# High weight block times both row halves in one 512-column matmul: feed-forward up and gate tiles, late expert up tiles

## The diff under test

The high and low rows now lie in one buffer, so that one matmul reads both as 512 columns: the high weight block times HTH goes to columns 0 to 255 of the bank, times HTL to columns 256 to 511. The low weight block times HTH still adds into columns 0 to 255. VectorE adds the two halves of the bank with a `tensor_reduce` whose innermost axis is the half, and writes 128x256 to SBUF; SiLU and GELU then work in SBUF, and the bank is free after VectorE's read. It holds for all 44 gate and up tiles of each of the four feed-forwards (their first two keep separate matmuls into the two halves) and for expert tiles 64 to 127 of both expert layers.

```diff
@@ -375,7 +375,8 @@
             return ctx.enter_context(nc.sbuf_tensor(name, [128, cols], dt))
 
         self.x = sbuf("X", 2048)[:, :].rearrange("p (t n) -> p t n", t=2)
-        self.ht = [sbuf(n, 2048, F32R)[:, :].rearrange("p (k t) -> p k t", k=8) for n in ("HTH", "HTL")]
+        self.both = sbuf("HT", 4096, F32R)[:, :].rearrange("p (h k t) -> p h k t", h=2, k=8)
+        self.ht = [self.both[:, h, :, :] for h in range(2)]
         with ExitStack() as shared:
             ring = shared.enter_context(nc.sbuf_tensor("RING", [128, NR * 1024], F32))
         low, hi = sbuf("LOW", NR * 1024, F32R), sbuf("HI", NHL * 1024, F32R)
@@ -774,7 +775,7 @@
                     *c.dve.at((s, "htl", k)))
 
 
-def project_two(pe, c, s, tiles):
+def project_two(pe, c, s, tiles, at=0):
 
     places = [c.tile(*x) for x in tiles]
     ps = [open_bank(pe, c, *x) for x in tiles]
@@ -786,12 +787,13 @@
             pe.matmul(o[:, 0:256], hi[:, k * 128:k * 128 + 128], c.ht[0][:, k, :], start=turn == 0, stop=False)
         pe.wait_ge(*c.by("lo", n))
         for k in range(8):
-            pe.matmul(o[:, 0:256], lo[:, k * 128:k * 128 + 128], c.ht[0][:, k, :], start=False, stop=False)
+            pe.matmul(o[:, 0:256], lo[:, k * 128:k * 128 + 128], c.ht[0][:, k, :], start=False, stop=at > 0 and k == 7)
     for (n, hi, lo), o, x in zip(places, ps, tiles):
         for k in range(8):
             if n == places[0][0]:
                 pe.wait_ge(*c.by(s, "htl", k))
-            m = pe.matmul(o[:, 0:256], hi[:, k * 128:k * 128 + 128], c.ht[1][:, k, :], start=False, stop=k == 7)
+            m = pe.matmul(o[:, at:at + 256], hi[:, k * 128:k * 128 + 128], c.ht[1][:, k, :], start=at > 0 and k == 0,
+                          stop=k == 7)
         m.then_inc(*c.pe.at(("used", n), ("product", *x)))
 
 
@@ -806,6 +808,26 @@
             m = pe.matmul(ps[:, 0:256], w[:, k * 128:k * 128 + 128], c.ht[h][:, k, :], start=i == 0 and k == 0,
                           stop=i == 2 and k == 7)
     m.then_inc(*c.pe.at(("used", n), ("product", name, j)))
+
+
+def project_halves(pe, c, name, j):
+
+    n, hi, lo = c.tile(name, j)
+    ps = open_bank(pe, c, name, j)
+    pe.wait_ge(*c.by("hi", n))
+    for k in range(8):
+        pe.matmul(ps, hi[:, k * 128:k * 128 + 128], c.both[:, :, k, :], start=k == 0, stop=False)
+    pe.wait_ge(*c.by("lo", n))
+    for k in range(8):
+        m = pe.matmul(ps[:, 0:256], lo[:, k * 128:k * 128 + 128], c.ht[0][:, k, :], start=False, stop=k == 7)
+    m.then_inc(*c.pe.at(("used", n), ("product", name, j)))
+
+
+def halves_vector(dve, c, name, j, dst, event):
+
+    dve.wait_ge(*c.by("product", name, j))
+    ps = c.psum(name, j).rearrange("p (h t) -> p t h", h=2)
+    dve.tensor_reduce(dst, ps, AX.X, ALU.add).then_inc(*c.dve.at(event, ("free", name, j)))
 
 
 def last_slots(pe, c, name, ks, lhs, ready):
@@ -2034,7 +2056,7 @@
         peer_down_tensor(pe, c, f, j, j)
     for j in range(64, 130):
         if j < 128:
-            peer_up_tensor(pe, c, f, j, ())
+            project_halves(pe, c, f.u, j)
         if 66 <= j < 128:
             peer_down_tensor(pe, c, f, j - 2)
             modulation_tensor(pe, c, (f.v, j - 2))
@@ -2058,11 +2080,11 @@
 
 
 def peer_up_scalar(act, c, f, j):
+    if j >= 64:
+        act.wait_ge(*c.by(f.s, "up", j))
+        act.activation(f.act_of(c, j), f.act_of(c, j), ACT.Gelu_apprx_tanh).then_inc(*c.act.at((f.s, "gelu", j)))
+        return
     act.wait_ge(*c.by("product", f.u, j))
-    if j >= 68:
-        act.wait_ge(*c.by(f.s, "weighed_lo", j - 4))
-    elif j >= 64:
-        act.wait_ge(*c.by(f.s, "weighed", 63))
     act.activation(f.act_of(c, j), c.psum(f.u, j)[:, 0:256], ACT.Gelu_apprx_tanh).then_inc(
         *c.act.at((f.s, "gelu", j), ("free", f.u, j)))
 
@@ -2312,6 +2334,9 @@
             feed(dve, c, "dve", f.v, j - 2)
         if 65 <= j < 129:
             peer_rest_vector(dve, c, f, j - 1)
+        if j < 128:
+            dve.wait_ge(*c.by(s, *(("weighed_lo", j - 4) if j >= 68 else ("weighed", 63))))
+            halves_vector(dve, c, f.u, j, f.act_of(c, j), (s, "up", j))
         if j >= 66:
             modulation_vector(dve, c, (f.v, j - 2))
     modulation_vector(dve, c, ("end", s))
@@ -2336,6 +2361,7 @@
         self.g, self.u, self.d = (f"f{x}{s[3]}{s[4]}" for x in "gud")
         self.hidden = [c.arena[s, n][:, :].rearrange("p (c t) -> p c t", c=22) for n in "hl"]
         self.sg = [c.at(s, T00 + 256 * n, 256) for n in range(2)]
+        self.su = c.at(s, T00 + 512, 256)
         self.scale = c.const(f"fn{'1' if s[3] == 'A' else '2'}_{s[4]}")
 
 
@@ -2343,10 +2369,10 @@
     f = Ffn(c, s)
     norm_tensor(pe, c, s)
     begin_stage(pe, c, s)
-    project_two(pe, c, s, [(f.g, 0), (f.u, 0)])
+    project_two(pe, c, s, [(f.g, 0), (f.u, 0)], 256)
     for j in range(1, 22):
-        project(pe, c, f.g, j)
-        project(pe, c, f.u, j)
+        project_halves(pe, c, f.g, j)
+        project_halves(pe, c, f.u, j)
     for k in range(20):
         output_slot(pe, c, f.d, k, k == 0, False, [f.hidden[0][:, k, :], f.hidden[1][:, k, :]],
                     (c.by(s, "hidden_hi", k), c.by(s, "hidden_lo", k)))
@@ -2364,11 +2390,8 @@
         ssd_loads(act, c, f"ssd{f.l}")
     for j in range(22):
         feed(act, c, "act", f.g, j)
-        act.wait_ge(*c.by("product", f.g, j))
-        if j >= 2:
-            act.wait_ge(*c.by(s, "hidden_lo", j - 2))
-        act.activation(f.sg[j % 2], c.psum(f.g, j)[:, 0:256], ACT.Silu).then_inc(
-            *c.act.at((s, "silu", j), ("free", f.g, j)))
+        act.wait_ge(*c.by(s, "gate", j))
+        act.activation(f.sg[j % 2], f.sg[j % 2], ACT.Silu).then_inc(*c.act.at((s, "silu", j)))
         feed(act, c, "act", f.u, j)
         act.wait_ge(*c.by(s, "gated", j))
         act.activation(f.hidden[0][:, j, :], f.sg[j % 2], ACT.Copy).then_inc(*c.act.at((s, "hidden_hi", j)))
@@ -2383,11 +2406,14 @@
     begin_stage(dve, c, s)
     for j in range(22):
         feed(dve, c, "dve", f.g, j)
+        if j >= 2:
+            dve.wait_ge(*c.by(s, "hidden_lo", j - 2))
+        halves_vector(dve, c, f.g, j, f.sg[j % 2], (s, "gate", j))
         feed(dve, c, "dve", f.u, j)
-        dve.wait_ge(*c.by("product", f.u, j))
+        halves_vector(dve, c, f.u, j, f.su, (s, "up", j))
+        dve.wait_ge(*c.by(s, "up", j))
         dve.wait_ge(*c.by(s, "silu", j))
-        dve.tensor_tensor(f.sg[j % 2], c.psum(f.u, j)[:, 0:256], f.sg[j % 2], ALU.mult).then_inc(
-            *c.dve.at((s, "gated", j), ("free", f.u, j)))
+        dve.tensor_tensor(f.sg[j % 2], f.su, f.sg[j % 2], ALU.mult).then_inc(*c.dve.at((s, "gated", j)))
         dve.wait_ge(*c.by(s, "hidden_hi", j))
         dve.tensor_tensor(f.hidden[1][:, j, :], f.sg[j % 2], f.hidden[0][:, j, :].bitcast(F32), ALU.subtract).then_inc(
             *c.dve.at((s, "hidden_lo", j)))
```

## What the kernel has to compute

```python
def swiglu(x, w_gate, w_up, w_down):           # 1024 -> 2816 -> 1024
    return (jax.nn.silu(x @ w_gate) * (x @ w_up)) @ w_down

def peer_ffn(h, w_q, sub_keys, u, v):
...
        ue = u[eid]
        ve = v[eid]
        a = jax.nn.gelu(jnp.einsum('td,thkd->thk', xc, ue)).astype(jnp.float32)
        return jnp.einsum('thk,thkd->td', (g * a).astype(ve.dtype), ve)
```

## Baseline

| what | kernel before |
|---|---|
| timed executions, median of 3 | 3339.4 us |
| span of the profiled execution (its own time, first to last instruction) | 3335.1 us |
| TensorE matmul | 3218.4 us, 97% of the span, 22739 instructions |
| TensorE weight load | 2871.8 us, 86% |
| VectorE | 2410.0 us, 72%, 4140 instructions |
| ScalarE | 1665.9 us, 50% |
| GpSimd | 503.8 us, 15% |
| mean granted TensorE clock | 0.989 |

### Its profile

The page is one execution under the profiler, slowest core; times in us unless marked ns, Lnnn a source line. Parts: engine busy times, 40 slices in busy tenths (PEclk is TensorE's granted clock), DMA queues, the critical chain, the costliest instruction groups (busy, mean ns, idle before and its releaser), DMA issues.

```text
span 3335.1 us, 57375 instructions
## 1 busy us (share of the span) xinstructions
PE 3218.4 (97%) x22739; PEld 2871.8 (86%) x22739; DVE 2410.0 (72%) x4140; ACT 1665.9 (50%) x2679; POOL 503.8 (15%) x363
## 2 busy tenths in 40 slices
PE   6999999999999889999999999999999999999999
PEld 6789887889898669987789999989879999888798
DVE  7879999777667559899966556558775555687754
ACT  3454555444454464455544445446554444565543
POOL 1169100000000258600000000001240000022300
PEclk9899999999999999999999999999999999999999
DMA  8445455577766225545566665555345555544355
GB/s 330 159 134 183 130 158 167 189 252 240 244 213 243 83 65 165 158 134 169 170 195 219 190 187 170 184 182 169 114 132 172 184 179 184 173 149 138 124 183 168
DMA packets 160537, 582.27 MB, mean 175 GB/s; under 512 B 18449, under 2 KB 20241, under 8 KB 160145
## 3 DMA queue, kind: packets, MB, share of 16 engines
q1 hardware_dynamic: 156528, 569.69, 53.4%
q10 hardware_dynamic: 3168, 8.35, 0.7%
q0 software_dynamic: 576, 0.57, 0.1%
HBM read 576.96 MB, written 1.05 MB: 173 GB/s over the span
## 4 chain that ended last, share of the span: by engine, by line
PE 83%; DVE 10%; DMA 2%; ACT 2%; issue 2%; POOL 1%; ACTq 0%; DVEq 0%; POOLq 0%
PE P L806 22%; PE P L1997 20%; PE P L1974 19%; PE P L857 11%; PE P L1960 2%; DVE LOW L521 1%; DVE ssd_a L2790 1%; PE P L786 1%; DMA RING<-in_pv 1%; DMA RING<-in_pu 1%; PE P L824 1%; PE P L882 1%; ACT HI L508 1%; PE P L1053 1%; PE P L789 1%
## 5 line engine op out<-in xcount | busy, mean ns | idle before, releaser
L521 DVE TENSOR_TENSOR LOW<-RING,HI 128x1024 fp32r<-128x1024 f32 x882 | 1073.4, 1227 | 382.9 <-ACT HI L508 382.1
L508 ACT ACTIVATE HI<-RING 128x1024 fp32r<-128x1024 f32 x988 | 1035.6, 1053 | 374.7 <-DMA RING<-in_pu 153.3
L806 PE MATMUL P<-HTH,HI 128*128 128x256 f32 x2240 | 324.6, 288 | 9.1 <-DVE ssd_a L2824 4.8
L806 PE MATMUL P<-HTH,LOW 128*128 128x256 f32 x2240 | 318.5, 285 | 7.5 <-DVE LOW L521 7.5
L806 PE MATMUL P<-HTL,HI 128*128 128x256 f32 x2240 | 316.7, 284 | 0.0
L806 PEld LDWEIGHTS P<-HTH,HI 128*128 128x128 f32 x2240 | 291.1, 193 | 20.0 <-issue 7.8
L1974 PE MATMUL P<-HTH,HI 128*128 128x256 f32 x2048 | 300.4, 287 | 6.0 <-DVE peer_eq L2233 3.6
L806 PEld LDWEIGHTS P<-HTH,LOW 128*128 128x128 f32 x2240 | 291.1, 193 | 10.6 <-DVE LOW L521 10.6
L1974 PEld LDWEIGHTS P<-HTH,HI 128*128 128x128 f32 x2048 | 274.9, 191 | 20.0 <-issue 6.7
L806 PEld LDWEIGHTS P<-HTL,HI 128*128 128x128 f32 x2240 | 291.2, 193 | 0.0
L1974 PE MATMUL P<-HTL,HI 128*128 128x256 f32 x2048 | 290.9, 285 | 0.0
(11 more groups left out here) (436 smaller groups left out, 5134.5 us busy)
## 6 DMA issues: line engine op xcount, KB each, us to landing
RING<-in_pu SPq DMA_DIRECT2D x256, 512.0 KB, 3.6
RING<-in_pv SPq DMA_DIRECT2D x256, 512.0 KB, 3.6
RING<-in_ada SPq DMA_DIRECT2D x64, 512.0 KB, 4.7
RING<-in_fgA SPq DMA_DIRECT2D x44, 512.0 KB, 4.3
RING<-in_fuA SPq DMA_DIRECT2D x44, 512.0 KB, 4.3
RING<-in_fdA SPq DMA_DIRECT2D x44, 512.0 KB, 4.3
RING<-in_fgB SPq DMA_DIRECT2D x44, 512.0 KB, 3.6
RING<-in_fuB SPq DMA_DIRECT2D x44, 512.0 KB, 3.6
```

What stands on the lines that cost most here:

```text
L508: act.activation(c.his[i % NHL], c.raw[m % NR], ACT.Copy).then_inc(*c.hi.at(("hi", m)))
L521: eng.tensor_tensor(c.low[m % NR], c.raw[m % NR], c.his[i % NHL].bitcast(F32), ALU.subtract).then_inc(*sig.at(("lo", m)))
L806: m = pe.matmul(ps[:, 0:256], w[:, k * 128:k * 128 + 128], c.ht[h][:, k, :], start=i == 0 and k == 0, stop=i == 2 and k == 7)
```

## Forecast, written ahead of the run

TensorE set the pace, with at most 19 us to save; VectorE's added sums were to take it over. Feed-forwards +13 us, first late expert part +10, second keeping its 4, stated as about +16: 3355 us, range 3321 to 3380.

## Measured

Change in run time: -0.73%.

The changed kernel took 3313.5 us (median of four executions, 3309.5 to 3318.1) against 3338.3 us of the kernel before beside it (3335.6 to 3341.3): a ratio of 0.9927, with a 95% interval of 0.9914 to 0.9940, 24.8 us less. The forecast was 3355 us.

A forecast was written before the change was run, and what follows sets the result against it.

The forecast's parts named there:

- the size of the sum on VectorE: One reduction of 512 PSUM elements a tile, halves 256 elements apart: estimated at 1.0 to 1.15 us, 0.7 if contiguous.
- VectorE's round: VectorE's work per gate and up pair in a feed-forward: 3.7 us, 5.7 to 6.0 with two sums.
- take over the pace of the feed-forwards: VectorE outlasts TensorE's 5.63 us per gate and up pair: some 0.15 us lost in 88 rounds, +13 us.
- 10 in the first expert layer's late part: Rounds with a modulation tile take VectorE 5.9 us against TensorE's 5.6: some 0.25 us in 40 rounds, +10 us.
- gained 4 in the second one's: The second expert layer's late part keeps its 4 us of gain.
- The forecast's way to the other side: Strided PSUM read costs no more than contiguous, feed-forward round 5.1 us, TensorE keeps pace: 3324 us; faster by over 0.2%: 0.36.
- 64 ns a tile: TensorE's saving: two 120 ns matmuls become one of 232, 8 ns saved each; 2.7 us a feed-forward.

## Afterwards

### Why the prediction was wrong

The forecast was 3355 us, slower by 16; the kernel took 3313.5, faster by 24.8.

**The main cause of the outcome is the merged matmul itself.** One matmul of 512 columns took 230 ns where two of 256 took 240, and TensorE set the pace in the feed-forwards. With the 512-column matmuls split into pairs of 256 again and all else of the change kept, the kernel took 3339.8 us, 1.0018 times the kernel before, and the time between two feed-forwards' down products was 193.22 us, as before the change; merged it is 189.56.

**The step that failed is the size of the sum on VectorE.** The forecast took 1.0 to 1.15 us for adding the bank's halves, from two slow strided reads of the old trace (a reduction of 2048 fp16 elements in 3929 ns, a gate product in 620 ns instead of 424). It takes 0.69 us. Both rows read SBUF. Ten reductions run by themselves showed that from PSUM summing elements that lie far apart takes as long as summing neighbours (691 to 693 ns each, by two and by eight), and that SBUF is slow where eight or sixteen runs are interleaved, but not with two (by eight 1011 against 686 ns, by two 693 against 686, in fp16 by sixteen 3572 against 2286). The Trainium skill, page "SBUF — State Buffer", section "Specifications (TRN2)", says that SBUF has lines of 16 bytes and that full bandwidth wants at least two hits in each. The sums by eight and in fp16 agree with it; the sum by two, 256 elements apart, does not, at 693 ns, and there the measurement decides.

**VectorE's round was counted too long as well, so a dear sum would not have cost the feed-forwards what the forecast said.** The forecast added durations to 3.7 us plus two sums for a gate and an up tile, and had VectorE take over the pace of the feed-forwards at 5.7 to 6.0 us, 13 us lost. With an extra 0.42 us read ahead of each sum, so that a tile cost VectorE 0.42 + 0.68 = 1.10 us as forecast, such a round took 5.58 us although its durations and its one wait add to 5.98, because in the trace an instruction often starts before the one ahead of it has ended. The stretch between two down products grew by 0.57 us only, and stayed 3.1 us shorter than before the change. That kernel was slower than before (3347.3 us, 1.0035), near the forecast's total but by another way: in the late expert parts, which grew by 10 and 17 us against the kernel after. The forecast had seen a loss in the first of them alone.

**The sum of the forecast's own terms is off too.** It lost 13 us in the feed-forwards and 10 in the first expert layer's late part and gained 4 in the second one's. That makes +19 us, not +16, and 3358 us.

**The forecast's way to the other side came true, and its size was too small.** It named a sum of 0.7 us, TensorE still at the pace, and 3324 us. It counted 232 ns for a 512-column matmul, taken from the down product, and so 64 ns a tile. The gate and up tiles went from 2.88 to 2.79 us: 230 ns for the merged matmul, 87 ns a tile. That is 3.66 us in each feed-forward instead of 2.7, and 6.3 us in the second expert layer's late part instead of 4.

**In the first expert layer's late part the forecast had a loss of 10 us, and otherwise nearly the full gain; neither came.** From its first GELU to its last the part took 366.67 us before and 366.08 after, where two executions of the same code differed by 1.25. The forecast added the step that sums up a modulation tile to VectorE's round; in fact that step runs while VectorE would wait for ScalarE. The sum of the halves closes a ring of waits that was not in the forecast: sum, GELU on ScalarE, the next tile's high part behind GELU in ScalarE's order, VectorE's low part of it, the next sum. Its rounds with an up and a down tile were never shorter there than 5.26 us, where the shortest before the change took 4.60. With the modulation step put ahead of the sum, into that ring, the part took 21.2 us longer. With the high part made ahead of GELU, which opens it, the part took 6.2 us less, and the whole kernel 3305.5 us (0.9901 of before). That the ring held the gain back is what these two runs show; whether the new order of ScalarE would have helped the kernel before as well was not measured.

### What to carry to other kernels

One matmul of 512 columns in place of two of 256 saved some 11 ns here (87 ns for the eight of a tile); over thousands on an engine that sets the pace that is worth a cheap instruction elsewhere. A strided read is costed from a row with the same memory and the same pattern of runs, not from any slow strided row. Where a new instruction makes a second engine wait for the first, look at what stands behind that wait in the second engine's order, and whether the first needs it.

### What the runs showed of the hardware that was not expected

VectorE's read of PSUM took the same time at every distance tried: 512 elements summed by two at 256 elements apart, or by eight at 64 apart, took 692 and 691 ns, as neighbours did (691 to 693). In SBUF it was 693 ns with two interleaved runs, 256 elements apart, and 1011 with eight, 64 apart.

In the trace an instruction of VectorE often starts some 0.08 us before the one ahead of it has ended, so eight instructions and a wait that add to 5.98 us took 5.58.
